# Head 0 of the dilated attention is loaded before the phase begins, into memory that the projection has left

## The edit

The even heads' q, k and bias tiles no longer have memory of their own in the dilated phase. They are views of the first slot of h (`h_hi0` and `h_lo0`), which now stays allocated through both phases; the odd heads' tiles are allocated as before. When the projection has done with the first slot, that is during its last chunk, SyncE queues head 0's q and k for the first three chunks of positions and its bias, and some steps later the last 512 positions. GpSimd clears the half of q_lo0 that must be zero in the stick-breaking phase as well. At the end of that phase SyncE does not wait for its last stores any more; it waits for them in the dilated phase, behind the loads of head 0's values and ahead of those of head 1.

```diff
+    def __init__(self, nc, stack, h_hi, h_lo):
+        hi, lo = h_hi[:].rearrange("p k c -> p (k c)"), h_lo[:].rearrange("p k c -> p (k c)")
+        self.k_both, self.q_hi2, self.q_lo0 = [hi[:, 0:T]], [hi[:, T:2 * T]], [lo[:, 0:T]]
+        self.bias = [lo[:, T:T + 6 * P].bitcast(F32).rearrange("p (c u) -> p c u", c=3)]
...
+    def load_qk(self, sp, qk_hi_d, qk_lo_d, head, par, loaded, cols=slice(0, T)):
+        q, k = head * DH, head * DH + WIDTH
+        for tile, half, src, row in ((self.k_both, 0, qk_hi_d, k), (self.k_both, DH, qk_lo_d, k),
+                                     (self.q_hi2, 0, qk_hi_d, q), (self.q_hi2, DH, qk_hi_d, q),
+                                     (self.q_lo0, 0, qk_lo_d, q)):
+            sp.dma_start(tile[par][half:half + DH, cols].bitcast(F32), src[bass.ds(row, DH), cols]) \
+                .then_inc(loaded, 16)
...
 def stick_phase
+            def load_first(upto):
+
+                cols = slice(0, T - CH) if upto < NCH else slice(T - CH, T)
+                stored = A_TILES * (upto - 1) + 4
+                sp.wait_ge(a_done, A_TILES * (NCH - 1))
+                sp.wait_ge(a_stored[stored % 2], a_stored_by(stored))
+                heads.load_qk(sp, qk_hi_d, qk_lo_d, 0, 0, heads.first_loaded, cols)
+
+            def load_first_bias():
+                heads.load_bias(sp, toe_d, 0, 0)
...
+            plan(A_END[A_TILES * (NCH - 1) - 1] + 6, load_first, NCH - 1)
+            plan(A_END[A_TILES * (NCH - 1) - 1] + 8, load_first_bias)
+            plan(A_END[A_TILES * (NCH - 1) + 4] + 8, load_first, NCH)
...
-            for slot in range(2):
-                sp.wait_ge(y_stored[slot], 16 * GROUPS // 2)
-                sp.wait_ge(a_stored[slot], a_stored_by(A_GROUPS - 2 + slot))
...
+                if n == FIRST_FREE:
+                    pool.wait_ge(a_done, A_TILES * (NCH - 1))
+                    heads.set_zeros(pool, 0)
...
 def dilated_phase
-            heads.load_dilated(sp, qk_hi_d, qk_lo_d, toe_d, 0, 0)
             load_values(0, 0)
-            heads.load_dilated(sp, qk_hi_d, qk_lo_d, toe_d, 1, 1)
+            for slot in range(2):
+                sp.wait_ge(a_stored[slot], all_stored[slot])
+                sp.wait_ge(b_stored[slot], all_y_stored[slot])
+            heads.load_qk(sp, qk_hi_d, qk_lo_d, 1, 1, qk_loaded[1])
+            heads.load_bias(sp, toe_d, 1, 1)
             load_values(1, 1)
...
-            pe.wait_ge(q_zeros_set, 2)
...
+                    first = isinstance(it, int) and it == 0
+                    if first:
+                        pe.wait_ge(heads.zeros_set, par + 1)
+                    if first and par == 0:
+                        pe.wait_ge(heads.first_loaded, 16 * HeadTiles.FIRST_LOADS)
+                    else:
+                        pe.wait_ge(qk_loaded[par], at(it, 16 * HeadTiles.QK_LOADS, 16 * HeadTiles.QK_LOADS * par))
...
-            for par in range(2):
-                pool.memset(q_lo0[par][DH:P, :].bitcast(F32), 0.0).then_inc(q_zeros_set, 1)
             pool.sem_inc(merged, 1)
+            heads.set_zeros(pool, 1)
```

More of the change, by code:

```diff
@@ L645 @@
     QK_LOADS = 5
-    def __init__(self, nc, stack):
+    FIRST_LOADS = 2 * QK_LOADS
+    def __init__(self, nc, stack, h_hi, h_lo):
         m = Memory(nc, stack)
[L649 to L652, removed]
+        hi, lo = h_hi[:].rearrange("p k c -> p (k c)"), h_lo[:].rearrange("p k c -> p (k c)")
+        self.k_both, self.q_hi2, self.q_lo0 = [hi[:, 0:T]], [hi[:, T:2 * T]], [lo[:, 0:T]]
+        self.bias = [lo[:, T:T + 6 * P].bitcast(F32).rearrange("p (c u) -> p c u", c=3)]
@@ L653, in __init__ @@
         self.qk_loaded, self.bias_loaded = m.sems("a_qk_loaded", 2), m.sems("bias_loaded", 2)
[L655 to L665, removed]
+        self.first_loaded, self.zeros_set = m.sem("a_first_loaded"), m.sem("a_q_zeros_set")
@@ new lines, in add_odd, with set_zeros @@
+    def add_odd(self, nc, stack):
+        m = Memory(nc, stack)
+        for tiles, name in ((self.k_both, "k_both"), (self.q_hi2, "q_hi2"), (self.q_lo0, "q_lo0")):
+            tiles.append(m.sb(name, [P, T], F32R)[:])
+        self.bias.append(m.sb("bias", [P, 3, 2 * P])[:])
+    def set_zeros(self, pool, par):
+        pool.memset(self.q_lo0[par][DH:P, :].bitcast(F32), 0.0).then_inc(self.zeros_set, 1)
+    def load_qk(self, sp, qk_hi_d, qk_lo_d, head, par, loaded, cols=slice(0, T)):
[5 more added lines that the diff above has]
+                .then_inc(loaded, 16)
@@ L666, in load_dilated, with load_bias @@
+    def load_bias(self, sp, toe_d, head, par):
         for c in range(3):
@@ L670, in load_dilated, with stick_phase @@
             sp.dma_start(self.bias[par][:, c, :], band[:, 0:2 * P]).then_inc(self.bias_loaded[par], 16)
-def stick_phase(nc, spent, h_hi, h_lo, wa_d, h_d, qk_hi_d, qk_lo_d, gate_d, dv_d, vend_d, selector, mask, ident, y_d):
+def stick_phase(nc, spent, heads, a_stored, y_stored, h_hi, h_lo, wa_d, h_d, qk_hi_d, qk_lo_d, gate_d, dv_d, vend_d,
+                toe_d, selector, mask, ident, y_d):
     QB_STEPS = NCH * (NCH + 1) // 2 * QB
@@ L723, in stick_phase @@
     A_END = [next(s for s in range(STEPS) if DEALT[s] >= (a + 1) * KD * 3) for a in range(A_GROUPS)]
+    FIRST_FREE = next(n for n in range(GROUPS) if LAST[n] > A_END[A_TILES * (NCH - 1) - 1])
     def a_group(a):
@@ L760, in stick_phase @@
         q_loaded, gate_loaded = m.sems("qb_loaded", Q_SLOTS), m.sems("b_gate_loaded", 2)
-        v_end_loaded, y_stored = m.sems("v_end_loaded", 2), m.sems("b_y_stored", 2)
+        v_end_loaded = m.sems("v_end_loaded", 2)
         sel_loaded, mask_loaded, sel_done = m.sem("sel_loaded"), m.sem("mask_loaded"), m.sem("sel_done")
         zeros_set, q_zeros_set = m.sem("b_zeros_set"), m.sem("b_q_zeros_set")
-        wa_loaded, h_loaded, a_stored = m.sems("wa_loaded", 2), m.sems("h_loaded", 2), m.sems("a_stored", 2)
+        wa_loaded, h_loaded = m.sems("wa_loaded", 2), m.sems("h_loaded", 2)
         a_done, a_first, a_second = m.sem("a_done"), m.sem("a_first"), m.sem("a_second")
@@ L1087, in _, with dilated_phase @@
                     add_halves(LAST.index(s - VALUES_LAG - 1))
-def dilated_phase(nc, qk_hi_d, qk_lo_d, gate_d, va_d, toe_d, ident, y_d):
+    return [a_stored_by(A_GROUPS - 2 + slot) for slot in range(2)], [16 * GROUPS // 2] * 2
+def dilated_phase(nc, heads, a_stored, all_stored, b_stored, all_y_stored, qk_hi_d, qk_lo_d, gate_d, va_d, toe_d, ident, y_d):
     TURN_HEADS = 2
@@ L1151, in dilated_phase @@
         m = Memory(nc, stack)
-        heads = HeadTiles(nc, stack)
+        heads.add_odd(nc, stack)
         k_both, q_hi2, q_lo0, bias = heads.k_both, heads.q_hi2, heads.q_lo0, heads.bias
@@ L1187, in dilated_phase @@
         last_step, last_merged = m.sem("last_step"), m.sem("last_merged")
-        y_done, gated, q_zeros_set = m.sem("y_transposed"), m.sem("gated"), m.sem("a_q_zeros_set")
+        y_done, gated = m.sem("y_transposed"), m.sem("gated")
         y_stored = m.sems("a_y_stored", 2)
@@ L1261, in _ @@
                     sp.wait_ge(rows_done, 2 + at(it, 2 * OBANKS, (par + 1) * OBANKS))
-                    heads.load_dilated(sp, qk_hi_d, qk_lo_d, toe_d, at(it, 2, 2 + par), par)
+                    heads.load_qk(sp, qk_hi_d, qk_lo_d, at(it, 2, 2 + par), par, qk_loaded[par])
+                    heads.load_bias(sp, toe_d, at(it, 2, 2 + par), par)
                     load_values(at(it, 2, 2 + par), par)
@@ L1281, in scores @@
                 if b % NB == 0:
-                    pe.wait_ge(qk_loaded[par], at(it, 16 * HeadTiles.QK_LOADS, 16 * HeadTiles.QK_LOADS))
+                    first = isinstance(it, int) and it == 0
[5 more added lines that the diff above has]
+                        pe.wait_ge(qk_loaded[par], at(it, 16 * HeadTiles.QK_LOADS, 16 * HeadTiles.QK_LOADS * par))
                 pe.wait_ge(min_done, at(it, STEPS, b + 1))
@@ L1792, in build @@
         rstd = stack.enter_context(nc.sbuf_tensor("rstd", [P, TB], F32))
[L1793 to L1801, removed]
@@ L1802, in build @@
-        dilated_phase(nc, qk_hi_d, qk_lo_d, gate_d, va_d, toe_d, ident, y_d)
+        with ExitStack() as held:
+            h_hi = [held.enter_context(nc.sbuf_tensor("h_hi0", [P, KD, CH], F32R))]
+            h_lo = [held.enter_context(nc.sbuf_tensor("h_lo0", [P, KD, CH], F32R))]
+            with ExitStack() as mixing:
+                h_hi.append(mixing.enter_context(nc.sbuf_tensor("h_hi1", [P, KD, CH], F32R)))
+                h_lo.append(mixing.enter_context(nc.sbuf_tensor("h_lo1", [P, KD, CH], F32R)))
+                with ExitStack() as front:
+                    front_hi = h_hi + [front.enter_context(nc.sbuf_tensor(f"h_hi{ch}", [P, KD, CH], F32R)) for ch in (2, 3)]
+                    front_lo = h_lo + [front.enter_context(nc.sbuf_tensor(f"h_lo{ch}", [P, KD, CH], F32R)) for ch in (2, 3)]
+                    spent = front_phase(nc, x, w_tiles, ln0_g, ln0_b, rel_bias, onehot, toe_d, qk_hi_d, qk_lo_d, gate_d,
```

(8 more changed lines are left out.)

## The computation

```python
h = layer_norm(x, ln0_g, ln0_b)
proj = einsum('btd,dc->btc', h, w_in[l])
qa, ka, va, qb, kb, vb, gate = split(proj, split_at, axis=-1)
ya = dilated_mixture(heads_a(qa), heads_a(ka), heads_a(va), rel_bias)   # 8 heads of 64
yb = stick_breaking(heads_b(qb), heads_b(kb), heads_b(vb))              # 8 heads of 64
y = concatenate([ya, yb], axis=-1) * silu(gate)
out = einsum('btc,cd->btd', y, w_out[l]) + b_out[l]
h = layer_norm(DEEPNORM_ALPHA * h + out, ln_g[l], ln_b[l])

# dilated_branch, three times per head with (window, dilation) = (128,1), (512,4), (2048,16):
s = einsum('brnqhd,brnkhd->brnhqk', qf, kf) / sqrt(dh) + bias   # keys gathered by stride
p = exp(s - max(s)); o = einsum('brnhqk,brnkhd->brnqhd', p, vf) / sum(p)
```

## Baseline

| | |
|---|---|
| median of 3 runs | 1849.25 us (1848.52 to 1852.55) |
| profiled execution, its own time | 1847.95 us |
| its span | 1846.1 us |
| TensorE matmul busy | 1710.6 us (93%) |
| VectorE busy | 1179.2 us (64%) |
| ScalarE busy | 806.2 us (44%) |
| GpSimd busy | 194.5 us (11%) |
| mean granted TensorE clock | 0.963 |

### One profiled run, no edit

The page is one execution under the profiler, slowest core; times in us unless marked ns, Lnnn a source line. Parts: engine busy times, 40 slices in busy tenths (PEclk is TensorE's granted clock), DMA queues, the critical chain, the costliest instruction groups (busy, mean ns, idle before and its releaser), DMA issues. The chain is left out here.

```text
span 1846.1 us, 27600 instructions
## 1 busy us (share of the span) xinstructions
PE 1710.6 (93%) x9138; PEld 1459.4 (79%) x9138; DVE 1179.2 (64%) x2323; ACT 806.2 (44%) x1993; POOL 194.5 (11%) x172
## 2 busy tenths in 40 slices
PE   5799999999968999999999999959989899859998
PEld 4577888888856888888888888849989899847886
DVE  5531123333246888888888888836767676665996
ACT  3341122212124555555555555537868687743000
POOL 2102100000000000000000000010222222200231
PEclk9899999999989999999999999977999999979999
DMA  4326855566276548464854453359888888446541
GB/s 165 132 80 227 313 205 182 191 209 211 103 182 183 171 135 256 164 186 145 274 156 156 153 172 132 103 133 211 182 204 182 193 189 190 110 129 225 185 153 60
DMA packets 235236, 320.01 MB, mean 173 GB/s; under 512 B 66781, under 2 KB 160408, under 8 KB 231516
## 3 DMA queue, kind: packets, MB, share of 16 engines
q1 hardware_dynamic: 230620, 308.90, 56.5%
q0 software_dynamic: 2400, 9.48, 1.6%
q10 hardware_dynamic: 2080, 0.01, 0.1%
HBM read 208.38 MB, written 109.94 MB: 172 GB/s over the span
## 5 line engine op out<-in xcount | busy, mean ns | idle before, releaser
L1000 ACT ACTIVATE WT_hi<-wt_ps 128x512 fp32r<-128x512 f32 (+1 forms) x320 | 170.9, 534 | 329.7 <-PE wt_ps L933 329.7
L1046 DVE TENSOR_TENSOR_SCAN W<-w,W,zeros 128x512 f32<-128x512 f32 x192 | 251.3, 1309 | 62.7 <-ACT w L992 61.9
L376 PE MATMUL proj<-h_hi,w_hi 128*128 128x512 f32 x640 | 259.1, 405 | 19.8 <-DVE h_lo L552 17.1
L376 PE MATMUL proj<-h_hi,w_lo 128*128 128x512 f32 x640 | 252.2, 394 | 0.0
L376 PE MATMUL proj<-h_lo,w_hi 128*128 128x512 f32 x640 | 251.8, 393 | 0.0
L1355 ACT ACTIVATE prob<-neg_s,rows 128x256 f32<-128x256 f32 (+1 forms) x384 | 173.5, 453 | 51.7 <-DVE rows L1415 47.8
L1054 DVE TENSOR_TENSOR WT_lo<-wt_ps,WT_hi 128x512 fp32r<-128x512 f32 (+1 forms) x320 | 187.3, 586 | 2.2 <-ACT WT_hi L1000 2.2
L1415 DVE CUSTOM_DVE_ANT_0 neg_s<-s_ps,bias 128x256 f32<-128x256 f32 (+1 forms) x384 | 122.6, 363 | 103.3 <-PE s_ps L1292 92.0
L1291 PE MATMUL s_ps<-k_both,q_hi 128*128 128x256 f32 (+1 forms) x384 | 151.9, 402 | 38.6 <-DMA q_lo<-qk_lo_d 20.6
L933 PE MATMUL wt_ps<-ident,W 128*128 128x128 f32 x1088 | 174.4, 276 | 4.9 <-DVE WT_lo L1054 4.1
L992 ACT ACTIVATE w<-z_ps 128x512 f32<-128x512 f32 (+2 forms) x320 | 169.2, 529 | 20.0 <-PE z_ps L923 20.0
(11 more groups left out here) (134 smaller groups left out, 3363.1 us busy)
## 6 DMA issues: line engine op xcount, KB each, us to landing
wa_hi<-wa_d SPq DMA_DIRECT2D x48, 512.0 KB, 3.8
wa_lo<-wa_d SPq DMA_DIRECT2D x48, 512.0 KB, 4.7
va<-va_d SPq DMA_DIRECT2D x32, 512.0 KB, 11.2
wa_d<-x_sb SPq DMA_DIRECT2D x24, 512.0 KB, 3.9
w_raw<-in_w_tiles SPq DMA_DIRECT2D x18, 512.0 KB, 4.9
moved<-move_d SPq DMA_DIRECT2D x16, 528.0 KB, 4.2
x_sb<-in_x SPq DMA_DIRECT2D x16, 512.0 KB, 5.9
qk_hi_d<-st SPq DMA_DIRECT2D x32, 256.0 KB, 2.9
```

What stands on the lines that cost most here:

```text
L376: last = pe.matmul(acc[n % ACC_SLOTS][:], w[w_slot(t)][:, k, :], h[ch][:, k, :], start=(k, a) == (0, 0), stop=(k, a) == (KD - 1, 2))
L1000: act.activation(WT_hi[n % PART_SLOTS][:, cols], t_ps[n % T_SLOTS][:, cols], ACT.Copy) \
L1046: dve.tensor_tensor_scan(W[n % W_SLOTS][:, 0:width][:, ::-1], w[n % W_IN][:, 0:width][:, ::-1], above[:, ::-1], first, ALU.mult, ALU.max). ...
```

## Forecast, written ahead of the run

TensorE was taken to set the pace on both sides of the boundary, idle 20.59 us between. Gap 16.8 plus clock 9, minus 2 for the remaining dip and 2 for waiting on values, gave 22 us: 1827 us, range 1819 to 1837.

## On the chip

Faster: a run takes 0.71% less time than it did.

| | before | after |
|---|---|---|
| median | 1848.88 us (6 runs) | 1835.49 us (6 runs) |
| ratio, 95% interval | | 0.9929 (0.9910 to 0.9949) |
| profiled span | 1846.1 us | 1832.8 us |

The kernel became 13.4 us faster. The forecast was 1827 us (1819 to 1837): the direction and the range hold, the latter by 1.5 us, and the gain is 13.4 us where 22 were forecast.

A forecast was written before the change was run, and what follows sets the result against it.

The forecast's parts named there:

- second term: After the boundary into the dilated phase: TensorE's half-clock stretch mostly goes, 9 us gained, 2 given back after the short gap.
- this term: Between stick-breaking and dilated phase: scores start 3.8 us after the last matmul instead of 20.6, minus 16.8 us.
- clock term: Start of the dilated phase: 33 us of work take about 21 at full clock; 9 us counted, 2 given back.
- 2 us allowed for waiting on head 0's values: Start of the dilated phase: head 0's values, still loaded after the boundary though first in the queue, cost 2 us.

## Looking back

### Why the prediction was right on the direction and the range, and sized the second term wrongly

- The main cause of the gain is that head 0's q and k no longer travel while TensorE waits. TensorE's idle time between the stick-breaking and the dilated phase fell from 20.59 to 4.56 us, 16.0 us, and the kernel went from 1848.9 to 1835.5 us, ratio 0.9929 (0.9910 to 0.9949). With the loads of head 0's q, k and bias put back behind the boundary, the idle time was 18.65 us and the time 0.9980 (0.9965 to 0.9996) of the kernel before: 14.1 of the 16.0 us are the lead of the loads. With the wait for the last stores alone put back at the end of the phase, the idle time was 6.22 us: 1.7 us are that wait.
- The forecast for this term was 16.8 us, right in mechanism and nearly in size. The 0.8 us missing is the entry into the new phase: 0.5 us were allowed for it behind the last issue, and 1.29 us passed.
- The step that failed is the clock term, a gain of 9 us less 2, 7 of the 22 us. The forecast took the 33 us at half clock (granted 0.50) behind the 20.6 us gap for the gap's doing, saw about 5 us of it in another stretch after a 5.84 us gap, and concluded that a short gap would leave only a short dip. In the first profile of the changed kernel the term gave nothing: after the gap of 4.56 us the clock stood at 0.50 for 33 us, the same as before, and the 65th matmul of the scores started 33.9 us after the first, against 34.0. A second profile of the same kernel with the same gap had 11 us. With 14 more matmuls that cut the idle time to 1.39 us, one profile had 10 us and the other 31. So the length of the gap does not set the length of the low stretch.
- In all eight profiles of these kernels the clock was at 0.50 from 5 to 11 us after the first score product, whatever stood in front. It came back at 11 us in three of them, at 26 in one, at 33 in three and at 39 in one. What decides between these is not shown. Nor is it shown that a long gap has no part in it: the two profiles with gaps above 18 us had 33 and 39. One trace cannot price such a term.
- The term was also too large, even where the low stretch was short. Between the 33rd and the 65th matmul of the scores head 0 took 25.5 us in the profile with the long low stretch and 19.0 us in the one with the short stretch, 6.5 us. The forecast compared 4.75 matmuls per us at 0.50 with 7.4 at 1.00, in stretches with different matmuls, and took 3 us off because other engines would pace the narrow first bunches. The profile shows no wait of TensorE in them. They take q and k at every 16th position, and these matmuls start 0.22 us apart at 0.50 and at 1.00 alike, while the products with the values go from 0.21 to 0.11 us. So part of head 0's work gains nothing from the higher level; that the step of 16 is the reason is not shown by a run of its own.
- The clock falls there without a gap too. In the kernel with 24 dense matmuls at the start of the phase, the granted clock had risen to 1.00 by their end and fell to 0.50 for about 7 us in the first bunches of head 0, with TensorE busy in the profile throughout. The Trainium skill, "TensorE: Matmul & The Clock Gate", section "Part 1: The HAM clock gate", says that "the default state is throttled, and activity releases the throttle". The burst agrees: it rose from 0.50 to 1.00 under dense matmuls. Head 0's matmuls do not: issued without a pause in the profile, they ran at 0.50 for up to 39 us, and the measurement decides. The section also calls the number of slow matmuls at a kernel's start run-variable, with 6, 11 or 14 in one kernel; the 33 and the 11 us of one and the same kernel agree that it varies, but not in size, since the first 30 us of the long stretch hold 142 matmuls.
- The 2 us allowed for waiting on head 0's values were not needed: TensorE shows no wait on them, and the first 32 matmuls of the scores took 8.5 us, as before.
- The rest of the balance is scatter between executions for the most part. The stick-breaking phase ended 1.2 us later than in the kernel before, but 0.3 us earlier than there in the second profile of the changed kernel. Of the 2.0 us more from the first score product to the first output product, 1.7 are idle time before the latter, 12.85 us against 11.12; the second profile had 11.07.
- That the range (1819 to 1837 us) held says little for the clock term: 16 us of gap alone lead from 1849 to 1833 us, inside it.

### What to carry to other kernels

At a boundary between phases, look at what the first instruction waits for: here loads moved into a stretch before the boundary, because a buffer that had become free early was used for them, gave back 14 us of idle time. Count a lower clock after a gap as scatter, not as a gain, until two or more profiles of the same kernel show it alike, and price it from the same matmuls at either level. A wait for a last store at the end of a phase can move behind the next phase's first loads, and was worth 1.7 us of idle time here.

### What was not expected of the hardware

The granted clock fell to 0.50 while TensorE was issuing matmuls without a pause, 4.4 us behind a burst that had raised it to 1.00, and stayed there for about 7 us. For one kernel with one gap of 4.56 us the half-clock stretch lasted 33 us in one execution and 11 us in another. And score matmuls that take q and k at every 16th position start 0.22 us apart at granted 0.50 and at 1.00 alike.
